# Second block's output product tile by tile, with the first query between the two tiles

### What is the reference?

```python
merged = sigmoid(ga) * (ya @ w_proj_a) + sigmoid(gb) * (yb @ w_proj_b)
x = x + merged @ w_out                                  # the output product, 1024 x 1024
xt = rmsnorm(x, norm2_g)

q = (xt @ w_q).reshape(t, 8, 2, 128)                    # the queries: 8 heads, 2 halves
sc = einsum("thpc,hpnc->thpn", q, sub_keys)             # scores against 128 keys each
top_s, top_i = top_k(sc, 16)                            # the route: 16 x 16 pairs, the best 16
cand_s = top_s[:, :, 0, :, None] + top_s[:, :, 1, None, :]
best_s, best_pos = top_k(cand_s.reshape(t, 8, 256), 16)
idx = take(top_i[0] * 128 + top_i[1], best_pos)
gate = softmax(best_s)
act = einsum("cd,ced->ce", xt, u[idx])                  # 16 rows of u and of v for each token and head
x = x + einsum("ce,ced->cd", gelu(act) * gate, v[idx])
out = rmsnorm(x, norm_f_g)
```

### What was edited?

The output product is made for tile 0 first, all four quarters of `w_out`. Behind it TensorE turns tile 0's rows and makes the first query and its scores, with tile 1's product placed between and behind them, then turns tile 1's rows and makes queries 1 and 2. The merge, the splits, the root of the mean square and the scaling are done by tile as well, and VectorE begins the first route ahead of tile 1's additions. For this the split of the second half of `w_out` gets lead buffers of its own (`half_lead3`) and its rests are made on GpSimd. The small buffers and the row buffers are re-placed; buffers 1 and 4 are now free only when tile 1's product of the first and second column half is done (`out2_done` 3 and 4). The last chunk of `w_q` goes to another ring slot, and is loaded when tile 1's lead products of the second quarter are done. On ScalarE the gate powers of unit 0 and tile 1's turned rows, squares and root come ahead of queries 1 and 2.

```diff
--- before.py
+++ after.py
@@ -103,7 +103,7 @@
-QUERIED_FIRST = 3
+QUERIED_FIRST = 2
...
@@ -258,6 +258,7 @@
+        half_lead3 = [acts(f"half_lead3{b}", [P, CHUNK_COLS // 2], (8, 20)[b], F32R) for b in range(2)]
...
@@ -392,40 +393,42 @@
-        qT = [acts(f"qT{b}", [P, 2, T], 64 + 2 * b) for b in range(2)]
-        keysT = acts("keysT", [P, HP, NKEYS], 40)
-        sc = acts("sc", [P, PEER_HEADS, NT, 2, NKEYS], 48)
-        gain22_row = acts("gain22_row", [P, D], 68)
-        squares = acts("squares", [P, D], 64)
...
-        ROWS_AT = ([ACTS + 8192 * b for b in range(5)] + [ARENA + 16384 * OUT2_LAST + 8192 * b for b in range(2)]
-                   + [ARENA + 16384 * LEAD_SLOT + 8192 * b for b in range(2)] + [ARENA + 16384 * WQ_FIRST + 8192 * b for b in range(2)])
+        ROWS_AT = ([ACTS, ACTS + 8 * 1024] + [ARENA + 16384 * OUT2_SLOTS[0] + 8192 * b for b in range(2)]
+                   + [ACTS + kib * 1024 for kib in (20, 52, 60)] + [ARENA + 16384 * OUT2_SLOTS[1] + 8192 * b for b in range(2)]
+                   + [ARENA + 16384 * WQ_FIRST + 8192 * b for b in range(2)])
...
@@ -605,6 +609,8 @@
+            if n == CH_WQ + 3:
+                return LEAD_SLOT
             return BLOCK2_SLOTS[(n - CH_IN2) % len(BLOCK2_SLOTS)]
...
@@ -645,8 +652,10 @@
-                return out2_done, 2 * (n - CH_OUT2 + 1)
+                return out2_done, n - CH_OUT2 + 3
             return query_done, 4 * (n - CH_WQ + 1) + 2
+
+        OUT2_LEADS_USED = 2 * SPLIT_OUT2 + 1
...
@@ -711,10 +720,13 @@
+        def turned_at(t, k):
+            return bank[TILE_ROW_BANK[t][k // 4][k % 4 // 2]][:, (k % 2) * P:(k % 2 + 1) * P]
+
             if j < QUERIED_FIRST:
-                return bank[QUERY_FIRST_BANK[e]][:, tok]
+                return bank[QUERY_FIRST_BANK[j][e]][:, tok]
...
+            j = QUERIED_FIRST + 1 + unit // NT
...
+        OUT2_LEAD_COUNT = {2 * SPLIT_OUT2 + i: 2 * SPLIT_OUT2 + 1 + order for i, order in ((0, 0), (2, 1), (1, 2), (3, 3))}
...
         def half_lead(i, half):
-            return half_view((half_lead1 if i < SPLIT_IN2 else half_lead2)[half], HALVES[i][half][0], 0)
+            leads = half_lead1 if i < SPLIT_IN2 else half_lead2 if i <= SPLIT_OUT2 else half_lead3
+            return half_view(leads[half], HALVES[i][half][0], 0)
...
-        QUERY_FIRST_BANK = [4, 1]
+        QUERY_FIRST_BANK = [(4, 2), (4, 0)]
-        ROW_BANK = [2, 3, 7, 0]
+        TILE_ROW_BANK = [((2, 3), (7, 0)), ((7, 0), (1, 6))]
...
@@ -1005,12 +1020,14 @@
             for i in range(2):
                 load(CH_OUT2 + i, dram["w_out_2"][i])
 
-            for i in range(3):
-                load(CH_WQ + i, dram["w_q"][i])
-            sp.wait_ge(merged_ready, 4)
+            load(CH_WQ, dram["w_q"][0])
+            sp.wait_ge(branch_done, 1)
             sp.dma_start(keysT[:, :, :], dram["keysT"].rearrange("c (a n) -> c a n", n=NKEYS)).then_inc(keys_in, 16)
             sp.dma_start(gain22_row[:, :], dram["gain22_row"].broadcast_to([P, D])).then_inc(gain_in, 16)
-            load(CH_WQ + 3, dram["w_q"][3])
+            for i in (1, 2):
+                load(CH_WQ + i, dram["w_q"][i])
+            sp.wait_ge(half_hi_used, OUT2_LEADS_USED)
+            sp.dma_start(ring[LEAD_SLOT][:, :], dram["w_q"][3]).then_inc(ring_full[LEAD_SLOT], 16)
             sp.wait_ge(query_done, 2 * len(QUERIES))
             sp.dma_start(gain_f[:, :], dram["norm_f_g"].broadcast_to([P, D])).then_inc(gain_in, 16)
 
@@ -1073,6 +1090,12 @@
                 with pool.Fori(2, PAIRS) as pair:
                     for j in range(2):
                         expert_input(2 * pair + j, j, False)
+
+            for half in range(2):
+                n = 2 * (SPLIT_OUT2 + 1) + half
+                pool.wait_ge(half_hi, OUT2_LEAD_COUNT[n])
+                pool.tensor_tensor(half_in(ring_rest, SPLIT_OUT2 + 1, half), half_in(ring, SPLIT_OUT2 + 1, half),
+                                   half_lead(SPLIT_OUT2 + 1, half).bitcast(F32), ALU.subtract).then_inc(late_rest, 1)
 
             for i in range(PICKS):
                 unit, b = i // TOPK, i % ROWS_HELD
@@ -1086,6 +1109,10 @@
                     pool.wait_ge(row_used, i - ROWS_HELD + 1)
                 elif b >= 9:
                     pool.wait_ge(*chunk_read(CH_WQ))
+                elif b == 1:
+                    pool.wait_ge(out2_done, 3)
+                elif b == 4:
+                    pool.wait_ge(out2_done, 4)
                 pool.indirect_dma_start(held[b][:, :], None, dram["uv"],
                                         bass.IndirectOffsetOnAxis(ap=row_of[:, i:i + 1], axis=0)).then_inc(row_full[b], 16)
...
@@ -1359,32 +1386,53 @@
                 act.wait_ge(merged_ready, i + 1)
                 act.activation(sg_hi[:, 2 * i:2 * i + 2, :], sga[:, 2 * i:2 * i + 2, :], ACT.Copy).then_inc(merged_hi, 1)
 
+            def high_merged_tile(i, t):
+                act.wait_ge(merged_ready, 2 + 2 * t + i - 1)
+                tok = slice(t * P, (t + 1) * P)
+                act.activation(sg_hi[:, 2 * i:2 * i + 2, tok], sga[:, 2 * i:2 * i + 2, tok], ACT.Copy).then_inc(merged_hi, 1)
+
+            def late_lead(half):
+                act.wait_ge(branch_done, (1, 8)[half])
+                chunk = HALVES[SPLIT_OUT2 + 1][half][0]
+                ring_wait(act, chunk)
+                act.activation(half_lead(SPLIT_OUT2 + 1, half), half_in(ring, SPLIT_OUT2 + 1, half), ACT.Copy).then_inc(half_hi, 1)
+
             act_half(act, SPLIT_PROJ + 1, 0)
             act_half(act, SPLIT_PROJ + 1, 1)
             high_merged(0)
             act_half(act, SPLIT_OUT2, 0)
             high_merged(1)
+            late_lead(0)
             act_half(act, SPLIT_OUT2, 1)
-            high_merged(2)
-            act_half(act, SPLIT_OUT2 + 1, 0)
-            high_merged(3)
-            act_half(act, SPLIT_OUT2 + 1, 1)
+            late_lead(1)
+            high_merged_tile(2, 0)
+            high_merged_tile(3, 0)
             act.wait_ge(stat_root, 4)
             act.activation(stat_warm[:, :], stat_sd[:, :], ACT.Sqrt)
-
-            def turned_rows(part):
-                act.wait_ge(row_turned, part + 5)
+            high_merged_tile(2, 1)
+            high_merged_tile(3, 1)
+
+            def turned_rows(t, part):
+                act.wait_ge(row_turned, 5 + 2 * t + part)
                 for k in (4 * part, 4 * part + 1):
-                    last = act.activation(nT[:, k, :], bank[ROW_BANK[k // 2]][:, (k % 2) * T:(k % 2 + 1) * T], ACT.Copy,
-                                          scale=pr("gain22", k))
+                    last = act.activation(nT[:, k, t * P:(t + 1) * P], turned_at(t, k), ACT.Copy, scale=pr("gain22", k))
                 last.then_inc(nT_act, 1)
 
-            turned_rows(0)
-            act.wait_ge(h_ready, H_COUNT[4])
-            act.activation(xhat[:, 0, :], h[:, 0, :], ACT.Square, accum_out=stat_ss[:, 0:1]).then_inc(stat_sum, 1)
-            turned_rows(1)
-            act.wait_ge(stat_mean, 5)
-            act.activation(stat_sd[:, :], stat_ms[:, :], ACT.Sqrt).then_inc(stat_root, 1)
+            def tile_square(t, half):
+                act.wait_ge(h_ready, H_COUNT[3] + 2 * t + half + 1)
+                act.wait_ge(stat_sum, 5 * NT + 2 * t + half)
+                act.activation(tile_sq[:, :], h[:, t, half * 512:(half + 1) * 512], ACT.Square,
+                               accum_out=(stat_ss, stat_ss2)[half][:, t:t + 1]).then_inc(stat_sum, 1)
+
+            def tile_root(t):
+                act.wait_ge(stat_mean, 5 + t)
+                act.activation(stat_sd[:, t:t + 1], stat_ms[:, t:t + 1], ACT.Sqrt).then_inc(stat_root, 1)
+
+            tile_square(0, 0)
+            turned_rows(0, 0)
+            turned_rows(0, 1)
+            tile_square(0, 1)
+            tile_root(0)
 
             def query_out(j):
                 tok = token_span(QUERIES[j][1])
@@ -1398,6 +1446,7 @@
             def score_out(j):
                 a, tiles = QUERIES[j]
                 act.wait_ge(score_done, j + 1)
+                act.wait_ge(scale_ready, 2 + tiles[-1])
                 for t in tiles:
                     act.activation(sc[:, a, t, :, :].rearrange("p e n -> p (e n)"),
                                    bank[SCORE_BANK][:, 2 * t * NKEYS:2 * (t + 1) * NKEYS],
@@ -1424,16 +1473,20 @@
                 act.activation(squares[:, 0:512], h[:, t, 0:512], ACT.Square, accum_out=stat_ss[:, t:t + 1]).then_inc(stat_sum, 1)
 
             def final_root(t):
-                act.wait_ge(stat_mean, 5 + t + 1)
+                act.wait_ge(stat_mean, 6 + t + 1)
                 act.activation(stat_sd[:, t:t + 1], stat_ms[:, t:t + 1], ACT.Sqrt).then_inc(stat_root, 1)
 
             query_out(0)
-            act.wait_ge(scale_ready, 2)
             score_out(0)
-            for j in range(1, QUERIED_FIRST):
+            gate_powers(0)
+            turned_rows(1, 0)
+            turned_rows(1, 1)
+            for half in range(2):
+                tile_square(1, half)
+            tile_root(1)
```

(232 more changed lines are left out.)

### What does the profiler show before the change?

The page is one execution under the profiler, slowest core; times in us unless marked ns, Lnnn a source line. Parts: engine busy times, 40 slices in busy tenths (PEclk is TensorE's granted clock), DMA queues, the critical chain, the costliest instruction groups (busy, mean ns, idle before and its releaser), DMA issues.

```text
span 1465.9 us, 15283 instructions
## 1 busy us (share of the span) xinstructions
PE 1281.5 (87%) x5264; PEld 683.3 (47%) x5264; DVE 717.3 (49%) x1553; ACT 533.2 (36%) x1281; POOL 348.4 (24%) x309
## 2 busy tenths in 40 slices
PE   6998899999899988899999778979787878789776
PEld 6884443333333323488898334344343424344322
DVE  4273310010001000388767896666767776666655
ACT  4342121111111111455763534435253444344434
POOL 5810000000000000000000443525344343526430
PEclk9998899999999999999999889989899999989898
DMA  9562799999999999974335999999999999999996
GB/s 357 184 247 118 312 427 401 429 429 430 427 430 427 428 430 425 334 326 149 131 112 202 419 420 406 420 419 403 418 410 420 414 419 400 421 420 419 420 420 278
DMA packets 63979, 531.39 MB, mean 363 GB/s; under 512 B 12072, under 2 KB 14376, under 8 KB 16552
## 3 DMA queue, kind: packets, MB, share of 16 engines
q0 software_dynamic: 36864, 268.45, 44.5%
q1 hardware_dynamic: 27048, 262.09, 44.0%
HBM read 529.47 MB, written 1.97 MB: 363 GB/s over the span
## 4 chain that ended last, share of the span: by engine, by line
PE 62%; DMA 21%; DVE 10%; ACT 4%; issue 2%; SPq 0%; POOL 0%; ACTq 0%; DVEq 0%
PE bank L2010 20%; DMA held<-in_uv,row_of 11%; PE bank L1716 11%; PE bank L799 7%; DMA ring_pair<-in_w_gate_up 6%; PE bank L1636 5%; DMA up_b<-in_w_gate_up 4%; PE bank L1969 4%; PE bank L1756 3%; PE bank L800 2%; DVE held L2617 2%; PE bank L1541 2%; PE bank L1953 1%; PE bank L1887 1%; PE bank L1595 1%
## 5 line engine op out<-in xcount | busy, mean ns | idle before, releaser
L2010 PE MATMUL bank<-held,diags 128*128 128x512 f32 x1024 | 487.4, 634 | 108.2 <-ACT diags L1420 108.0
L1089 POOL DMA_INDIRECT held<-in_uv,row_of x256 | 268.9, 1050 | 589.2 <-PE bank L2010 347.2
L2010 PEld LDWEIGHTS bank<-held,diags 128*128 128x128 f32 x1024 | 203.4, 203 | 387.8 <-issue 227.7
L2284 DVE TENSOR_TENSOR hid<-bank,hid 64x512 f32<-64x512 f32 x32 | 22.2, 695 | 396.7 <-ACT hid L1228 396.7
L2617 DVE SCALAR_TENSOR_TENSOR held<-held,bank 128x1024 f32<-128x1024 f32 x128 | 153.1, 1219 | 96.9 <-DMA held<-in_uv,row_of 96.9
L2617 DVE SCALAR_TENSOR_TENSOR held<-held,gain_row 128x1024 f32<-128x1024 f32 x128 | 153.7, 1223 | 94.0 <-DMA held<-in_uv,row_of 93.9
L1716 PE MATMUL bank<-ring_pair,x_blk 128*64 128x512 f32 x672 | 151.8, 605 | 11.9 <-DMA ring_pair<-in_w_gate_up 11.9
L1415 ACT ACTIVATE gelus<-dots 128x1 f32<-128x1 f32 x256 | 50.9, 199 | 212.1 <-DVE held L2617 211.4
L1420 ACT ACTIVATE diags<-const,hidden 128x128 f32<-128x128 f32 x256 | 102.9, 402 | 62.1 <-PE bank L2010 55.8
L1228 ACT ACTIVATE hid<-bank 64x512 f32<-64x512 f32 x32 | 18.9, 590 | 276.2 <-PE bank L1716 276.2
L1064 POOL COPY x_blk<-xs 128x512 f32 x31 | 19.2, 620 | 416.5 <-PE bank L1716 375.7
(11 more groups left out here) (383 smaller groups left out, 1530.3 us busy)
## 6 DMA issues: line engine op xcount, KB each, us to landing
ring_pair<-in_w_gate_up SPq DMA_DIRECT2D x20, 4096.0 KB, 30.4
ring<-in_w_down SPq DMA_DIRECT2D x32, 2048.0 KB, 21.4
ring<-in_w_in SPq DMA_DIRECT2D x14, 2048.0 KB, 12.0
gate_a<-in_w_gate_up SPq DMA_DIRECT2D x9, 2048.0 KB, 25.2
up_a<-in_w_gate_up SPq DMA_DIRECT2D x9, 1024.0 KB, 26.9
up_b<-in_w_gate_up SPq DMA_DIRECT2D x9, 1024.0 KB, 29.1
ring<-in_w_out SPq DMA_DIRECT2D x4, 2048.0 KB, 7.4
ring_pair<-in_w_gate_up SPq DMA_DIRECT2D x4, 2048.0 KB, 19.1
```

The source lines that it names most:

```text
L1089: pool.indirect_dma_start(held[b][:, :], None, dram["uv"], bass.IndirectOffsetOnAxis(ap=row_of[:, i:i + 1], axis=0)).then_inc(row_full[b], 16)
L2010: last = pe.matmul(bank[SUM_BANK[t] + half][:, :], diags[i % DIAGS][:, :], held[i % ROWS_HELD][:, D + half * 512:D + (half + 1) * 512], st ...
```

### How long did it take before?

| | us |
|---|---|
| median of 3 runs | 1465.04 |
| lowest and highest run | 1462.52, 1465.24 |
| span of the profiled execution | 1465.9 |

### What was expected?

DMA was taken to bound the kernel from the first gather on; starting the gathers 11 us earlier, minus 5 us for the query-weight load, gave about 6 us, maybe one more: 1458.5 us, between 1454 and 1463.5.

### Did it help?

The kernel needs nearly the same time, 0.37% more.

| | before | changed |
|---|---|---|
| median, us (20 runs each, taken together) | 1465.42 | 1470.24 |
| lowest and highest, us | 1460.99, 1470.05 | 1463.86, 1474.41 |
| ratio to before | | 1.0037, 95% interval 1.0026 to 1.0048 |
| span of the profiled execution, us | 1465.9 | 1472.4 |

A forecast was written before the change was run, and what follows sets the result against it.

The forecast's parts named there:

- What bounds the kernel: From the first gather on, DMA bounds the kernel (share 1.01 at 415 GB/s); the end follows the gathers' start and other bytes.
- The start of the gathers: Before the steady gather stream: first gather 10 to 12 us earlier, second, near 793, 10 us earlier.
- The sum: Whole kernel: 11 us gained at the start minus 5 for the load, about 6 us, maybe one more from the gap.
- The load of the last query weights: Beside the first gathers: 2.1 MB at 415 GB/s costs 5 us, part perhaps hidden in the gap behind the first gather.
- The first release of a row buffer: Behind tile 1's queries and ScalarE's table loads: a release no earlier than 820.3 us could leave DMA idle over 6 us.
- way to the slow side: At the first buffer release: no earlier release, later picks behind, DMA idle over 6 us, about 1469 us; slower given 0.09.
- the missing 11 us at the start: Ahead of the gathers: the gain entered for an earlier first gather, placed 10 to 12 us earlier.
- the 6 us that it promised: Whole kernel: net gain of about 6 us, to 1458.5 us; faster was given a chance of 0.78.

### Why the kernel became slower and not 6 us faster

**The main cause: two small VectorE additions waited for GpSimd.** The change gives the two subtractions that make the rests of `w_out`'s second half to GpSimd, where they run from 768.11 to 778.27 us (5.52 and 4.69 us). In that time VectorE merges tile 0's last quarters. Its products, which read one operand from PSUM, took 0.41 to 0.42 us; its additions of two operands in SBUF took 4.06 and 3.94 us instead of 0.42, and ended at 773.91 and 778.55 us, just behind the end of each GpSimd instruction. The rest that TensorE needed next stood behind them on VectorE, TensorE idled 6.76 us in the middle of tile 0's product, and then ran 6.2 us at a granted clock of 0.55, near the lower of its two levels (1.2 GHz), where it had run at 1.00 (2.4 GHz). GpSimd's own results were not late: they were done at 773.63 and 778.27 us, and TensorE came to read them at 786.09 and 789.33 us. With only these two subtractions put back on VectorE, the additions took 0.42 us, the first gather went out 5.8 us earlier, and the kernel took 1465.4 us, ratio 1.0002 (0.9984 to 1.0019) to the kernel before, against 1.0037 (1.0026 to 1.0048) for the changed one. The Trainium skill states it so (SBUF — State Buffer, "Who interferes with whom"): a VectorE instruction with two inputs in SBUF contends with a GpSimd instruction that reads SBUF, one with at most one such input does not, outside its 2-port modes, and the one that issues second blocks until the other's instruction is finished. The trace agrees, 4.06 us against 0.42 for the additions and an unchanged 0.41 us for the products.

**What bounds the kernel: right.** The prediction said that DMA bounds the gathers and that the end follows their start and the bytes among them. From 840 to 940 us the DMA share is 1.01 before and after, and across the runs the time from the second to the last gather follows the bytes and the dry stretches: taking away a shortfall of 4.1 us shortened it by 4.1 us, and taking away one of 1.9 us by 1.8.

**The start of the gathers: the step that failed.** It was put 10 to 12 us earlier for the first gather and 10 us for the second. Counted from the first lead copy of `w_out`, where both executions are within 0.5 us of one another, the first gather moved from 36.6 to 35.5 us and the second from 39.2 to 40.2: the one that starts the steady stream became later. The sum had taken VectorE's operations at their old lengths and had not asked what GpSimd would run beside them. Even with the subtractions back on VectorE the first gather is 7.0 us earlier than in the kernel before and not 10 to 12, and the second 4.8 and not 10. There VectorE has 4.5 us of subtractions in the same stretch, TensorE waits 2.02 us for tile 0's first addition, and its granted clock is 0.72 over the 6 us around the end of that wait; what share of the missing 3 to 5 us each has was not taken apart.

**The load of the last query weights: right in sign, too large in size.** It was put at 2.1 MB at 415 GB/s, 5 us, less what the gap behind the first gather hides. That gap is 4.8 us, and the first gather fills about half of it. Where no buffer ran dry, leaving the load out took 2.4 us from the second to the last gather (630.2 to 627.8) and the ratio fell from 0.9988 (0.9970 to 1.0006) to 0.9969 (0.9955 to 0.9984). In the changed kernel it gave only 0.8 us by the medians and 0.2 us from the second to the last gather (632.4 to 632.3), as DMA then stood dry for 4.0 us instead of 1.9.

**The first release of a row buffer: named as the danger, not in the sum.** The prediction's way to the slow side was that the first release might come no earlier than before, 820.3 us, and that DMA would idle for more than 6 us. It put that case at about 1469 us. The measured 1470.2 us lies near, but by luck: most of it came by another way. The release came at 832.4 us, 12.6 us later from the first lead, for two reasons. VectorE adds tile 1 only after the whole first route (809.75 us), and query 1, query 2 (6.92 us) and a table load (1.28 us) follow: with the additions put ahead of the end of the route the release came 5.2 us earlier (63.3 us from the first lead instead of 68.6). The rest is mostly the late start itself: with the subtractions back on VectorE as well, it came at 56.8 us, against 56.0 in the kernel before. The idle time was smaller than feared: 369 and 391 GB/s in two stretches of 10 us against 420, so 1.9 us. It grows as soon as the start is mended (4.1 us, 276 GB/s in the worst 10 us). By the traces this and the load (2.4 us) take back the 4.8 us that the kernel with the rests on VectorE gains at the second gather, so that it is even with the old one and not faster; the times alone do not show the size. With tile 1's additions put ahead of the end of the route as well, nothing ran dry, and the ratio was 0.9988 (0.9970 to 1.0006); without the load too, 0.9969 (0.9955 to 0.9984).

**The sum as it came out.** In the two profiled executions, from the first lead, the last gather moved from 665.9 to 672.7 us, 6.8 us. The second gather is 1.1 us later, the load costs about 2.4, the dry buffers 1.9, which leaves 1.4 us that no run here assigns. The medians differ by 4.8 us. Against the forecast, the missing 11 us at the start are the largest error. The 5.8 us of them that came back with the subtractions on VectorE took the slowdown away but gave no gain: the forecast also had nothing for the dry buffers, and the 6 us that it promised were reached by no kernel here, not even with all three causes taken away (4.5 us by the ratio).

**What stays open.** How much the late release costs in the median: its removal gave 0.8 us alone and 1.7 us beside the rests on VectorE, within the intervals, while the traces gave 1.8 and 4.1 us from the second to the last gather. That GpSimd's subtractions could be placed where VectorE has no two-operand SBUF work was not tried.

### What carries over to other kernels?

Before work is moved to GpSimd to relieve VectorE, list VectorE's instructions in that stretch that read two operands from SBUF: here a 0.42 us addition took 4.06 us. When a stream into a fixed number of buffers is started earlier, look at the first release as well as at the first fill; 11 buffers at 2.47 us a gather (629.2 us for the 255 from the first to the last in the kernel before) cover 27 us and no more, and what is gained at the start comes back as a dry stretch if the release does not move with it. Count only the buffers that are free by then: two of the 11 waited here for the last reader of what had lain in them, and with an early start and the load left out DMA fell to 374 GB/s for 10 us already there. And compare landmarks of two traces from a common point just ahead of the change, as executions of the same code reached it up to 5 us apart here; from there on 1.5 us still lay between two of them.

### What did the runs show of the hardware?

- The wait of a VectorE addition ends with the GpSimd instruction that runs, not with the whole job: the additions ended 0.3 us behind the ends of the two GpSimd subtractions (773.63 and 778.27 us), and the VectorE products between them took 0.41 us. GpSimd lost time too: its first subtraction took 5.52 us, where the same operation had a median of 4.62 us in the kernel before, and the second 4.69. The first one started at 768.11 us, 1.0 us before the end of a VectorE subtraction of two SBUF operands (766.86 to 769.14 us, 2.28 us as ever), so here GpSimd seems to have been the one that waited; no run tested this alone.
- An idle time of 6.8 us on TensorE was followed by 6.2 us at a granted clock of 0.55, near the lower of the two levels; the group of 4 matmuls of 512 columns took 1.91 us there and 1.07 us at 1.00. After the shorter idle time of 2.02 us, with the rests on VectorE, the granted clock was 0.72 over 776 to 782 us.
- A load of 2 MB, of which a gap of 4.8 us behind the first gather hides a part, cost a DMA-bound stream about 2.4 us from the second to the last gather, and 0.2 us where the stream then ran dry for want of buffers.
